# Five small moves in the order of work around the scan steps of a hybrid SSD/attention/MoE kernel

**Profiler page.** How to read it: one execution, slowest core, us unless ns; L and a number is a source line. 1 busy time by engine, 2 the same in 40 slices (tenths; PEclk the granted TensorE clock), 3 DMA queues, 4 the chain that set the end, 5 groups by cost and what they waited for, 6 DMA issues and landing times.

```text
span 1420.1 us, 30508 instructions
## 1 busy us (share of the span) xinstructions
PE 1335.2 (94%) x12917; PEld 911.4 (64%) x12917; DVE 670.5 (47%) x1206; ACT 425.6 (30%) x1056; POOL 158.6 (11%) x182
## 2 busy tenths in 40 slices
PE   5999999999999999999999999999999989998876
PEld 2477866766677788646565566798658855564432
DVE  4497997768777855541222221153462622212112
ACT  2333544645454200401222221132360312221111
POOL 0000022232414100000111110000000001111110
PEclk8999999999999999999999999999999989999988
DMA  9866324644424532538999999695402389999993
GB/s 346 299 211 204 120 90 149 208 149 149 149 90 119 153 114 89 211 112 337 392 387 387 392 381 388 244 328 175 149 0 90 117 309 380 391 391 400 402 403 139
DMA packets 132222, 338.77 MB, mean 239 GB/s; under 512 B 13364, under 2 KB 63340, under 8 KB 125804
## 3 DMA queue, kind: packets, MB, share of 16 engines
q1 hardware_dynamic: 122571, 313.38, 60.5%
q0 software_dynamic: 6208, 12.60, 2.6%
q10 hardware_dynamic: 3296, 10.73, 2.0%
HBM read 327.88 MB, written 16.91 MB: 243 GB/s over the span
## 4 chain that ended last, share of the span: by engine, by line
PE 70%; DMA 9%; DVE 7%; SPq 6%; issue 4%; ACT 3%; POOL 1%; ACTq 0%; DVEq 0%; POOLq 0%
PE ps L1874 14%; PE ps L1490 12%; PE ps L1913 7%; PE ps L1744 6%; PE ps L1804 4%; SPq L685 4%; PE ps L1410 3%; DMA tmp<-in_moe_w_up 2%; PE ps L2203 2%; PE ps L1935 2%; PE ps L2113 2%; SPq L687 1%; DMA own<-in_moe_w_up 1%; PE ps L1465 1%; DMA ssb<-in_moe_w_up 1%
## 5 line engine op out<-in xcount | busy, mean ns | idle before, releaser
L1874 PE MATMUL ps<-ring,ssb 128*32 128x256 f32 x2368 | 138.4, 387 | 6.5 <-DMA ring<-in_moe_w_up 6.5
L2845 DVE COPY big<-ps 32x256 f32<-32x256 f32 x162 | 68.6, 423 | 145.8 <-PE ps L1913 144.1
L2836 DVE TENSOR_TENSOR ssb<-ssb,ps 128x128 f32<-128x128 f32 (+1 forms) x56 | 19.4, 347 | 247.8 <-ACT ssb L1214 247.8
L1874 PEld LDWEIGHTS ps<-ring,ssb 128*32 128x32 f32 x2368 | 80.1, 111 | 59.2 <-DMA ring<-in_moe_w_up 10.6
L1490 PE MATMUL ps<-hT,own 128*128 128x256 f32 x456 | 107.6, 384 | 1.1 <-ACT tmp L1003 1.1
L1227 ACT COPY big<-ps 32x256 f32<-32x256 f32 x162 | 58.7, 362 | 141.2 <-PE ps L1913 139.7
L1490 PEld LDWEIGHTS ps<-hT,own 128*128 128x128 f32 x456 | 83.8, 190 | 22.0 <-issue 10.3
L1874 PE MATMUL ps<-tmp,ssb 128*32 128x256 f32 x1568 | 88.7, 379 | 4.8 <-DMA tmp<-in_moe_w_up 4.8
L1214 ACT ACTIVATE ssb<-ps 128x128 f32<-128x128 f32 (+1 forms) x56 | 18.2, 325 | 249.0 <-PE ps L1874 249.0
L1058 ACT ACTIVATE ssb<-ps,dt 128x128 f32<-128x128 f32 x256 | 73.1, 370 | 48.9 <-PE ps L1554 48.3
L1874 PEld LDWEIGHTS ps<-tmp,ssb 128*32 128x32 f32 x1568 | 51.9, 110 | 39.5 <-DMA tmp<-in_moe_w_up 7.2
(11 more groups left out here) (462 smaller groups left out, 2343.2 us busy)
## 6 DMA issues: line engine op xcount, KB each, us to landing
ring<-in_ada_w SPq DMA_DIRECT2D x44, 1024.0 KB, 4.9
ring<-in_moe_w_gate SPq DMA_DIRECT2D x60, 512.0 KB, 11.8
ring<-in_moe_w_up SPq DMA_DIRECT2D x60, 512.0 KB, 16.1
ring<-in_moe_w_down SPq DMA_DIRECT2D x28, 1024.0 KB, 17.5
ring<-in_ssd_in_w SPq DMA_DIRECT2D x20, 1024.0 KB, 5.4
tmp<-in_moe_w_down SPq DMA_DIRECT2D x20, 1024.0 KB, 19.5
tmp<-in_moe_w_gate SPq DMA_DIRECT2D x37, 512.0 KB, 11.4
tmp<-in_moe_w_up SPq DMA_DIRECT2D x37, 512.0 KB, 14.6
```

Source lines behind the costliest of these rows:

```text
L1874: ins = pe.matmul(tiled_gu[32 * c:32 * c + 32, 2 * h + i, :].rearrange("p (r n) -> p r n", r=2), XgT[l][:, k * C + 32 * g:k * C + 32 * g + ...
L2845: ins = dve.tensor_copy(Y[s % 2][32 * g:32 * g + 32, 256 * c:256 * c + 256], tiled_y[32 * c:32 * c + 32, 2 * h + i, :])
```

**Starting point.**

- time, median of 3 runs: 1424.95 us (1421.93 to 1427.13)
- the profiled execution's own time / its span: 1421.93 us / 1420.1 us
- TensorE busy: 1335.2 us (94% of the span)
- VectorE / ScalarE / GpSimd busy: 670.5 / 425.6 / 158.6 us
- TensorE busy from 100 to 165 us (windows to w = 7): 64.31 of 65 us
- from 165 to 185 us (w = 8): 19.46 of 20 us
- from 185 to 208 us (step 0 and the start of step 1): 21.97 of 23 us
- from 300 to 316 us (end of step 6, step 7): 13.95 of 16 us
- from 316 to 412 us: 93.13 of 96 us

**Computes.**

```python
def ssd_chunked_scan(xs, dt, a_neg, bm, cm, h0, need_y):
...
    cum = jnp.cumsum(dt_c * a_neg.astype(f32).reshape(SSM_GROUPS, SSM_HPG), axis=2)
...
    states = jnp.einsum('bcjgn,bcjgh,bcjghp->bcghpn', b_c, decay_end, dtx)
...
    decay_in = jnp.exp(jnp.where(causal, seg, -jnp.inf))
    cb = jnp.einsum('bcign,bcjgn->bcijg', c_c, b_c)
    y_diag = jnp.einsum('bcijg,bcijgh,bcjghp->bcighp', cb, decay_in, dtx)
    y_off = jnp.einsum('bcign,bcghpn,bcigh->bcighp', c_c, h_prev, jnp.exp(cum))
...
    def project(h):
        zxbcdt = h @ in_w
        z = zxbcdt[..., :D_INNER]
        xbc = jax.nn.silu(centred_dwconv(zxbcdt[..., D_INNER:D_INNER + CONV_DIM], conv_w, conv_b))
...
        sh1, sc1, g1, sh2, sc2, g2 = jnp.split((silu_c @ ada_w[l] + ada_b[l])[:, None, :], 6, axis=-1)
```

**Patch.**

1. SyncE: the two ada units of step 0 are loaded behind pair 10, no longer ahead of pair 8; all other loads keep their order.
2. ScalarE: the tanh of channel block 16 goes from the end of step 0 to its start, ahead of the exponentials of step 1.
3. TensorE, steps 2, 6 and 10 (`early` has three uses): the last `state` product goes behind the step's fourth pair product.
4. TensorE, steps 0, 3, 7 and 11 (`early` has four): `rows_per_head` goes ahead of the ada unit.
5. VectorE: the four pieces of `split_cum` go from (0,0), (0,1) in window 6 and (1,0), (1,1) in window 7 to (0,0) in window 6 and (0,1), (1,0), (1,1) in window 7, the last one between the silu of the window's second block and its last sum.

```diff
-TANH_FIRST = {1: 17, 2: 18, 3: 19, 7: 21, 9: 22}
-TANH_LAST = {0: 16, 5: 20, 9: 23}
+TANH_FIRST = {0: 16, 1: 17, 2: 18, 3: 19, 7: 21, 9: 22}
+TANH_LAST = {5: 20, 9: 23}
@@ the order of the loads
     for w in range(FIRST_STEP_PAIR):
         if w + 1 < ADA_WINDOWS:
             early += [("ada", KD + 2 * w + 2), ("ada", KD + 2 * w + 3)]
-        elif w + 1 == ADA_WINDOWS:
-            early += [("ada", KD + 2 * ADA_WINDOWS + r) for r in range(2)]
         early += PAIR_ORDER[w + 2:w + 3]
     for n in range(STEPS):
+        if n < ADA_STEPS:
+            early += [("ada", KD + 2 * ADA_WINDOWS + 2 * n + r) for r in range(2)]
         early += [PAIR_ORDER[s + 2] for s, r in products_in(n) if r == 6]
-        if n + 1 < ADA_STEPS:
-            early += [("ada", KD + 2 * ADA_WINDOWS + 2 * n + 2 + r) for r in range(2)]
@@ TensorE, in a step
                     bank4(early[-2])
                 elif step:
                     rows_per_head(n + 1, DIRS[(n + 1) % 4][0])
-                if len(early) == 3:
-                    bank4(early[-1])
                 if len(todo) > 3:
                     pair_product(*todo[3])
                 if n % 4 == 1:
                     ada_turn(n // 4 + 2)
-                if len(early) == 3:
+                if early:
+                    bank4(early[-1])
                     rows_per_head(n + 1, DIRS[(n + 1) % 4][0])
-                elif early:
-                    bank4(early[-1])
                 if n < ADA_STEPS:
                     ada_unit(unit + 1)
-                if len(early) == 4:
-                    rows_per_head(n + 1, DIRS[(n + 1) % 4][0])
@@ VectorE, windows
                 elif w == 7:
-                    split_cum(1, 0)
+                    split_cum(0, 1)
                 sum_product(w, 1)
...
-                elif w == 6:
-                    split_cum(0, 0)
                 elif w == 7:
-                    split_cum(1, 1)
+                    split_cum(1, 0)
...
                 elif w == 6:
-                    split_cum(0, 1)
+                    split_cum(0, 0)
+                elif w == 7:
+                    split_cum(1, 1)
                 sum_product(w, 5)
```

**Effect.** The kernel now needs 0.57% more time.

The changed kernel takes 1433.66 us (median of 14 runs, 1427.56 to 1436.61) against 1424.34 us (14 runs, 1421.93 to 1430.11); the ratio is 1.0057, 95% interval 1.0044 to 1.0070. By this ratio it is slower by 0.57%, about 8.1 us (the two medians differ by 9.3 us, which is within the interval of 6.3 to 10.0 us), where 2.1 us was forecast.

The account below looks back on a forecast made before the run. The prediction took TensorE to bound the stretch that the change touches. Its terms, 1.5 (split) + 2.1 (step 0) - 1.5 (steps 6 and 7), gave +2.1 us, 1427.0 us, range 1423.0 to 1431.0 us.

Parts of the forecast that it names:

- The bound: The stretch the change touches: TensorE bounds it, idling 0.7 us in windows 1 to 7, so its delays delay the end.
- The first scan step: Step 0: exponentials wait behind the tanh of block 16 and ada weights land late; two overlapping delays, 2.1 us.
- The landing: Step 0: ada weights, issued behind the pair load of 184.00 us, land at about 192.1 us; TensorE wanted them at 190.07.
- The split: Window 7: the last piece stands ahead of the window's last sum; TensorE loses about 1.5 us, GpSimd working beside it.
- almost nothing: Steps 2 and 10 and the earlier rows_per_head: almost no effect, as no wait hangs on them.
- -1.5 us: Steps 6 and 7: loads issued up to 2.6 us earlier, the 1.44 us ada wait goes; about 1.5 us gained.
- The chances: Whole kernel: 0.13 faster, 0.69 within 0.3%, 0.18 slower.
- strongest case for slower: Split at half speed beside GpSimd, and two late ada transfers stopping TensorE twice: 1430.5 us; chance of slower 0.18.

**Why the prediction was wrong: a landing too early, a clock left out, a hidden wait overlooked.**

The measured outcome is 0.57% slower (ratio 1.0057, 1.0044 to 1.0070), about 8.1 us; the forecast was 1427.0 us, +2.1 us, most likely within 0.3%. The main cause is the ada weights of the first scan step. They are now loaded behind the weights of the tenth pair and come too late. With this one part of the change alone TensorE waited 3.18 us for them and then ran for 3.4 us at half the clock, the kernel was 1.0034 times as long (1.0021 to 1.0046), and TensorE reached the out projection 4.96 us later. With these weights loaded ahead of the tenth pair's and the rest of the change kept, that delay fell from 7.95 to 5.09 us. Second is the move of the split pieces (2.46 us alone). The tanh (1.57) and TensorE's new order (0.90) are smaller. All four alone add up to 9.9 us where together they make 7.95, since in the first step the waits for the tanh and for the weights fall together.

- **The bound.** The prediction held that TensorE bounds the stretch (64.31 us busy of 65) and that its delays reach the end. Right: no delay made in the windows was given back in the steps; with the split moved alone, 2.44 us stayed 2.44 to 2.47 us over all 16 steps.
- **The first scan step, a term of 2.1 us for the tanh and the late weights, measured 4.6.** This is the step that failed most. The step grew by 5.30 us in the changed kernel, of which 0.67 us belong to TensorE's new order. That the two delays overlap was right. But TensorE waited 1.55 and 1.22 us, 2.8 us in all, because the landing was put too early, and a clock at half speed added 1.7 us that the sum did not have.
- **The landing, too early by 1.0 to 1.2 us.** The prediction took 5.4 us for the pair's load and one more megabyte at 390 GB/s, 8.1 us from the issue of the pair's load. Measured were 9.1 us to TensorE's start in the changed kernel and 9.3 with the late load alone. The sum is right for two loads: in the kernel before, where the next load left 3.3 us behind the ada unit or later, that unit was there 7.8 to 7.9 us after the pair's issue, four times of four. Here the second ada unit left 0.6 us behind the first. Where the same three loads left together ahead of the tenth pair's, the first ada unit was there after 8.9 us. So a transfer comes later than its own bytes would need if another one is issued right behind it.
- **The clock, a term that was missing.** Behind the wait of 3.18 us the granted clock fell to half, 1.2 GHz, for 3.4 us, worth 1.7 us. Behind single waits of 1.55 us (tanh alone) and 1.44 us (the wait for ada weights in the kernel before; up to 1.64 us in other traces) it stayed at 2.4 GHz. In the changed kernel it fell behind two waits, 1.55 and 1.22 us, with 1 us of work between them; in the 6.1 us ahead of the fall TensorE was busy for 3.38 us. The Trainium skill says in "TensorE: Matmul & The Clock Gate", section "What's actually happening", that the full clock is not a boost but that "the default state is throttled, and activity releases the throttle". The trace agrees as far as it goes: the clock fell behind idle time, and it was back at 2.4 GHz 3.4 us later, when TensorE had worked without a wait.
- **The split, term of 1.5 us, measured 2.45.** The prediction named GpSimd beside it and priced nothing for it, leaving half speed to its slow case. The last piece is put where GpSimd begins its first two weightings, and two casts took 1.27 and 1.14 us instead of 0.42. With GpSimd held back until the piece was written they took 0.42 each and the delay fell from 2.44 to 0.88 us. So the work itself cost less than the forecast 1.5 us, since TensorE had something to do for part of it. The Trainium skill, "SBUF — State Buffer", section "SBUF: two separate sides", has VectorE, in a two-port mode or with two SBUF inputs, and GpSimd take a shared pair of ports as an exclusive lock, whichever starts first holding it for the whole instruction. The times agree: GpSimd's two operations ended at 166.93 and 168.11 us and the two slow casts ended 0.28 us later, one behind each; the third operation of the piece, started behind them, took its usual 0.68 us, and with GpSimd held back the weight sums beside it took 1.40 us for 0.68.
- **TensorE's order, "almost nothing" and -1.5 us, measured +0.9.** The wait of 1.44 us for weights in step 7 went as forecast. But the prediction held that no wait hangs on the exchange of `rows_per_head` and the ada unit, since none stood in the trace there. The ada unit of 1.06 us was what hid VectorE's copy of the last state: exchanged, `rows_per_head` waits 0.51, 0.51, 1.53 and 1.13 us in steps 0, 3, 7 and 11. In step 7 that eats 1.0 of the 1.44 us. Steps 6 and 7 together gained 1.0 us where 1.5 was forecast. Steps 2 and 10 gave nothing, as forecast.
- **The chances.** The strongest case for slower was put at 1430.5 us, with the split at half speed and the late transfers stopping TensorE twice. The first came true (3.1 us for 1.5); the late transfers stopped it once, and the other stop was the tanh's. That case lacked the clock, and its chance of 0.18 was too low for a change with four separate ways to lose and a single gain put at 1.5 us. Where TensorE is busy for 97% of the time there is little to gain.

What stays open: the marks, one trace for each kernel, give the parts to within 0.2 us, but the whole kernel's times can't confirm the tanh (1.0001, 0.9990 to 1.0011) or the order (1.0009, 0.9992 to 1.0026). Why TensorE regains 0.67 us in step 1 when `rows_per_head` comes early is open in part: its wait for ScalarE's exponentials there is 1.03 us in the kernel before and 0.30 us with the new order alone, but no run tried what shortens it.

**What to carry to other kernels.**

A load that is issued in one fixed order is as late as the slot of the load ahead of it: before moving one, read when the one ahead of it is released, and count every transfer issued right behind it as sharing its time. Filler work that stands in front of an instruction with no visible wait may be what hides that wait; compare the finish of the producer with the start of the consumer less the filler before exchanging the two. And in a stretch where TensorE is 97% busy, price an idle time of some 3 us as itself plus the half clock behind it (here 1.7 us more), and an operation of VectorE by whether GpSimd runs beside it (here 0.42 or 1.27 us).

**What the runs showed of the hardware.**

- In the scan steps the granted clock fell to half for 3.4 us behind one wait of 3.18 us or behind 1.55 and 1.22 us close together, and not behind single waits of 1.33 to 1.64 us.
- Of three loads of 1.05 MB issued within 1.1 us, at 409 GB/s, the first was there after 5.5 us and the second after 8.9 to 9.3 us; with only two issued together the second was there after 7.8 to 7.9 us in the kernel before.
- A cast of VectorE of 0.42 us, one input and one output, took 1.14 to 1.27 us beside GpSimd's tensor product; a sum of two inputs 1.40 us for 0.68.
